# Second MLP of a three-block kernel: up products of six chunks as seven block products instead of eight

**Profiler page.** One profiled execution on the slowest core, in us unless ns is written; L12 is line 12 of the kernel. 1 busy time (PEld: TensorE's weight loads), 2 busy tenths in 40 slices (PEclk: granted clock), 3 DMA queues, 4 the chain that ended last, 5 costly groups with the idle time before them and its releaser, 6 DMA issues.

```text
span 2252.1 us, 31187 instructions
## 1 busy us (share of the span) xinstructions
PE 2160.8 (96%) x11698; PEld 1805.9 (80%) x11698; DVE 1395.8 (62%) x1868; ACT 873.3 (39%) x1318; POOL 726.2 (32%) x438
## 2 busy tenths in 40 slices
PE   6999999999999999988999999999998999899997
PEld 5777678999999998764558888888877888788885
DVE  5689845875555554545654665455337652799997
ACT  3322234232222233235644112112223534677775
POOL 0011015254444445213335444435342243111011
PEclk7999999999999999999999999999999999899999
DMA  9699942122221222200003563333231234699996
GB/s 322 200 271 279 270 160 75 48 61 64 63 75 56 75 76 66 68 29 5 6 25 87 174 241 99 95 112 99 75 94 47 66 89 178 226 398 404 405 405 249
DMA packets 254624, 328.65 MB, mean 146 GB/s; under 512 B 15022, under 2 KB 200879, under 8 KB 242231
## 3 DMA queue, kind: packets, MB, share of 16 engines
q1 hardware_dynamic: 242524, 291.67, 39.5%
q10 hardware_dynamic: 8395, 22.41, 2.5%
q0 software_dynamic: 3600, 13.11, 1.6%
HBM read 299.17 MB, written 27.98 MB: 145 GB/s over the span
## 4 chain that ended last, share of the span: by engine, by line
PE 86%; DVE 8%; DMA 3%; ACT 1%; issue 1%; POOL 1%; ACTq 0%; SPq 0%; DVEq 0%; POOLq 0%
PE acc L742 39%; PE acc L3567 8%; PE pb L3585 4%; PE acc L3026 3%; PE acc L3174 3%; PE pa L3174 3%; PE acc L3090 2%; PE pa L3301 2%; PE acc L3287 2%; PE pb L3174 2%; DMA mod_raw<-in_w_mod 2%; PE pb L3314 2%; PE pb L2968 2%; PE acc L798 2%; PE acc L780 2%; PE pa L2915 1%
## 5 line engine op out<-in xcount | busy, mean ns | idle before, releaser
L681 POOL TENSOR_TENSOR wlo<-raw,whi 128x1024 fp32r<-128x1024 f32 x154 | 375.6, 2440 | 746.5 <-ACT whi L670 712.4
L670 ACT ACTIVATE whi<-raw 128x1024 fp32r<-128x1024 f32 x164 | 172.8, 1058 | 594.7 <-PE acc L742 523.2
L742 PE MATMUL acc<-ah,whi 128*128 128x512 f32 (+1 forms) x872 | 295.4, 373 | 4.3 <-DVE sg L2511 2.6
L742 PE MATMUL acc<-al,whi 128*128 128x512 f32 (+1 forms) x872 | 290.4, 367 | 0.0
L742 PE MATMUL acc<-ah,wlo 128*128 128x512 f32 (+1 forms) x872 | 290.1, 367 | 0.0
L1174 DVE TENSOR_TENSOR expert_lo<-expert_pair,expert_hi 128x1024 fp32r<-128x1024 f32 x192 | 224.5, 1219 | 14.5 <-ACT expert_hi L1169 14.5
L2190 DVE SCALAR_TENSOR_TENSOR x<-acc,mod,x 128x512 f32<-128x512 f32 (+1 forms) x174 | 109.5, 657 | 195.0 <-PE acc L742 195.0
L1169 ACT ACTIVATE expert_hi<-expert_pair 128x1024 fp32r<-128x1024 f32 x192 | 201.4, 1059 | 63.5 <-PE acc L3567 40.0
L742 PE MATMUL acc<-hid_hi,whi 128*128 128x384 f32 (+1 forms) x696 | 209.9, 355 | 2.0 <-DVE x L2190 1.6
L742 PE MATMUL acc<-hid_lo,whi 128*128 128x384 f32 (+1 forms) x696 | 208.1, 352 | 0.0
L742 PE MATMUL acc<-hid_hi,wlo 128*128 128x384 f32 (+1 forms) x696 | 208.0, 352 | 0.0
(11 more groups left out here) (584 smaller groups left out, 4458.2 us busy)
## 6 DMA issues: line engine op xcount, KB each, us to landing
raw<-in_w_ff SPq DMA_DIRECT2D x128, 512.0 KB, 4.0
mod_raw<-in_w_mod SPq DMA_DIRECT2D x80, 512.0 KB, 7.7
expert_pair<-in_expert_w_gate SPq DMA_DIRECT2D x32, 1024.0 KB, 8.0
expert_pair<-in_expert_w_up SPq DMA_DIRECT2D x32, 1024.0 KB, 7.7
expert_pair<-in_expert_w_down SPq DMA_DIRECT2D x32, 1024.0 KB, 7.2
raw<-in_w_in SPq DMA_DIRECT2D x30, 512.0 KB, 3.9
raw<-in_conv_w_pw SPq DMA_DIRECT2D x24, 512.0 KB, 12.7
expert_rows_dram<-zero_rows ACTq DMA_DIRECT2D x1, 12288.0 KB, 39.1
```

Of the source, the lines that this page charges most:

```text
L670: e.eng.activation(whi[e.n["q"] % 2][:, :], raw[r][:, :], ACT.Copy).then_inc(S["hi_ready"], 1)
L681: e.eng.tensor_tensor(wlo[b][:, :], raw[e.n["g"] % RING][:, :], whi[b][:, :].bitcast(F32), ALU.subtract).then_inc(S["lo_ready"], 1)
L742: ins = e.eng.matmul(o, w, m, start=keys.index(key) == n, stop=len(keys) - 1 - keys[::-1].index(key) == n)
```

**Timings so far.**

- time, median of 3 runs: 2255.76 us (2254.8 to 2258.33)
- the profiled execution: time, span: 2254.09 us, 2252.1 us
- busy in the span: PE, DVE, ACT, POOL: 2160.8, 1395.8, 873.3, 726.2 us
- mean granted TensorE clock: 0.982
- chain that ended last: PE 86%, DVE 8%, DMA 3%
- MLP of layer 0; MLP of layer 1: about 390 to 860 us; 1235 to 1580 us

**Task.**

```python
def sq_relu_mlp(h, w1, w2):
    return jnp.square(jax.nn.relu(h @ w1)) @ w2      # w1: 1024 x 4096, w2: 4096 x 1024

for i in range(DEPTH):                               # DEPTH = 2
    with_ctx = i < DEPTH - 1
    ...
    hl = modulate(rms_norm(xl, norm2_g[i]), mod_l[3], mod_l[4])
    xl = xl + mod_l[5][:, None, :] * sq_relu_mlp(hl, w_ff1[i], w_ff2[i])
    if with_ctx:
        ...
```

**Modification.** Layer 1's MLP now goes through `mixed_ff` too, with token halves of 256 columns (256 to 512 and 512 to 768). The sums of token halves are kept in columns 0 to 255 of `ah`, `al` and of the first hidden buffer, which in layer 1 belong to the context and are unused. `feed_forward` and the plain `mlp` go; functions of the scheme get a `layer`. ScalarE takes over the high part of the hidden tiles in layer 1. The tables and the bias of the third block, made beside this MLP, move to other places in its order, and their two transfers from SyncE's queue to ScalarE's.

```diff
+    w_mix = [w_mix, w_mix[0:2] + [sb("w_mix_first", [P, 512], at=e_at)]]
...
-    def feed_forward(e, up, down, up_steps=0, beside=None, head=None, tail=None):
...
+    def token_halves(layer):
+
+        return (slice(0, 384), slice(384, TOK)) if layer == 0 else (slice(CTX, 512), slice(512, TOK))
+
+    def live(layer):
+
+        return slice(CTX if layer else 0, TOK)
+
+    def pair_banks(layer, pair):
+
+        half = (384, 256)[layer]
         return (pa[:, 0:half], pa[:, 512:512 + half], pbk[:, 0:half]) if pair == 0 else \
             (pbk[:, 512:512 + half], acc[1][:, 0:half], acc[1][:, 512:512 + half])
...
+    def mixed_part(layer, n):
+
+        first, second = token_halves(layer)
+        if n == 3:
+            return al_full[:, 0:4, second], ah[:, 0:4, second], al[:, 0:4, second]
+        if layer == 0:
+            return mix_full[n][:, :, :], mix_hi[n][:, :, :], mix_lo[n][:, :, :]
+        if n == 2:
+            return hid_full[0][:, :, 0:CTX], hid_hi[0][:, :, 0:CTX], hid_lo[0][:, :, 0:CTX]
+        k = slice(4 * n, 4 * n + 4)
+        return al_full[:, k, 0:CTX], ah[:, k, 0:CTX], al[:, k, 0:CTX]
...
-        load_ff(1, {"after the first chunk": prepare_loads, "after the last up": prepare_line})
+        load_mixed_ff(1, prepare_loads)
...
+        def high_of_hidden(layer, b, j, number):
+
+            act.wait_ge(S["squared"], number + FROM["squared"])
+            act.activation(hid_hi[b][:, j, live(layer)], hid_full[b][:, j, live(layer)], ACT.Copy
+                           ).then_inc(S["hid_high"], 1)
...
-        high_ff()
+
+        def line_out():
+            act.wait_ge(S["tables_ready"], 1)
+            act.dma_start(rel_t.ap(), rel_line[:, :]).then_inc(S["prep_in"], 16)
...
+        high_ff(1, line_out, line_in)
...
-        split_only(e, 64 - 2 * SPLIT_SLOTS, low)
+        low_ff(1)
...
-                TT(w_mix[1][:, :], a[:, 0:512], b[:, 0:512], ALU.subtract).then_inc(S["weights_mixed"], 1)
+                TT(w_mix[layer][1][:, :], a[:, 0:512], b[:, 0:512], ALU.subtract).then_inc(S["weights_mixed"], 1)
...
             def down(chunk, j, b):
+                if bias and isinstance(chunk, int) and (chunk, j) == (7, 0):
+                    bias()
                 plain_down(chunk, j, b)
+                if tables and isinstance(chunk, int) and (chunk, j) == (5, 0):
+                    tables()
...
-        mlp(1, 3, LATENT, {"before the last up": prepare_tables, "before the last down": prepare_bias},
-            tail=last_rows_of_second)
+        mixed_mlp(1, 3, LATENT, last_rows_of_second, prepare_tables, prepare_bias)
...
             def mixed(chunk, b):
+                if tables and isinstance(chunk, int) and chunk == 7:
+                    pe.wait_ge(S["tables_ready"], 3)
                 for pair in range(2):
-                    banks = pair_banks(pair)
+                    banks = pair_banks(layer, pair)
...
-        mlp(LATENT, 32, lambda: split_head(3, 4, 6), lambda: split_tail(4, 4, (hid_hi[1], hid_lo[1])),
-            {"before the last up": prepare_tables, "before the last down": prepare_bias})
+        mixed_mlp(1, LATENT, lambda: split_head(3, 4, 6), lambda: split_tail(4, 4, (hid_hi[1], hid_lo[1])),
+                  prepare_tables, prepare_bias)
```

More of the change, by code:

```diff
@@ L575, in pair_raw, with piece_source @@
         return raw[2 * pair + {"11": 0, "12": 0}.get(which, 1)]
-    def piece_source(k):
+    def piece_source(layer, k):
         pair, which = k // 7, PAIR_ORDER[k % 7]
         return {"11": raw[2 * pair][:, 0:512], "12": raw[2 * pair][:, 512:1024], "s1": raw[2 * pair + 1][:, 0:512],
-                "22": raw[2 * pair + 1][:, 512:1024], "s2": w_mix[0][:, :], "s3": w_mix[1][:, :],
-                "s4": w_mix[2][:, :]}[which]
+                "22": raw[2 * pair + 1][:, 512:1024], "s2": w_mix[layer][0][:, :], "s3": w_mix[layer][1][:, :],
+                "s4": w_mix[layer][2][:, :]}[which]
@@ L584, in piece_place @@
     def piece_place(e, buffers, k):
         return buffers[(e.n["q"] + k // 2) % 2][:, k % 2 * 512:k % 2 * 512 + 512]
-    def pair_banks(pair):
+    def token_halves(layer):
[4 more added lines that the diff above has]
+        half = (384, 256)[layer]
         return (pa[:, 0:half], pa[:, 512:512 + half], pbk[:, 0:half]) if pair == 0 else \
@@ L591, in pair_banks @@
             (pbk[:, 512:512 + half], acc[1][:, 0:half], acc[1][:, 512:512 + half])
[L593 to L605, removed]
+    def mixed_operand(layer, which):
+        first, second = token_halves(layer)
+        plain = {"11": (slice(0, 4), first), "12": (slice(4, 8), first), "s4": (slice(4, 8), second),
+                 "s3": (slice(0, 4), second)}
+        if which in plain:
+            k, tokens = plain[which]
+            return ah[:, k, tokens], al[:, k, tokens]
+        return mixed_part(layer, ("s1", "s2", "22").index(which))[1:]
@@ L1175, in expert_low @@
                             ).then_inc(S["expert_lo"], 1)
-    U_TOTAL = 6 + 16 + 8 + 96 - 24 + 12 + 8 + 96 + 28 + 16 + 8 + 2 * (3 + 3) + 2 * 6 + 2 + 3
+    U_TOTAL = 6 + 16 + 8 + 96 - 48 + 12 + 8 + 96 + 28 + 16 + 8 + 2 * (3 + 3) + 2 * 6 + 2 + 3
     ctx.enter_context(nc.allow_non_contiguous_dma(reason="short rows of constants"))
@@ L1241, in _, with load_mixed_ff @@
         e.n["g"] = e.n["q"] = 3 * KT
[L1243 to L1251, removed]
+        def load_mixed_ff(layer, after_first=None):
+            up, down = A["w_ff1"][layer], A["w_ff2"][layer]
             def load_four(c, b):
@@ L1271, in load_up @@
             def load_up(c, j, b):
+                if after_first and (c, j) == (1, 0):
+                    after_first()
                 load_slot(e, up[:, c * 512 + j * P:c * 512 + j * P + P], KT)
@@ L1287, in load_mixed_ff @@
                      else load_down(c, j, b), lambda: None, first_up, last_down)
-        load_mixed_ff()
+        load_mixed_ff(0)
         for i in (8, 9, 0, 1, 2, 3, 4, 5, 6, 7, 10, 11):
@@ L1505, in _, with high_of_mixed, store_zeros @@
         split_norm_act(e, 1, 3, AFFINE[1], following=2)
-        def high_ff():
-            u0 = e.n["u"]
-            split_only(e, 8, high)
+        def high_of_hidden(layer, b, j, number):
+            act.wait_ge(S["squared"], number + FROM["squared"])
+            act.activation(hid_hi[b][:, j, live(layer)], hid_full[b][:, j, live(layer)], ACT.Copy
+                           ).then_inc(S["hid_high"], 1)
+        def high_of_mixed(layer, n):
+            full, high_part, _ = mixed_part(layer, n)
+            act.wait_ge(S["mixed"], n + 1 + 4 * layer + FROM["mixed"])
+            act.activation(high_part, full, ACT.Copy).then_inc(S["mix_high"], 1)
+        def store_zeros():
             act.wait_ge(S["zeros_made"], 1)
@@ L1512, in high_ff, with high_of_plain_chunks, piece_high @@
                           zero_rows[:, :].unsqueeze(1).to_broadcast([P, LIST, D])).then_inc(S["rows_zeroed"], 16)
[L1513 to L1539, removed]
+        def high_of_plain_chunks(layer):
+            for s in range(5, 12):
+                early()
+                if s < 10:
+                    high_of_hidden(layer, 0 if s == 5 else 1, 3 if s == 5 else s - 6, 29 * layer + s - 4)
+                if 6 <= s < 9:
+                    high_of_mixed(layer, s - 6)
+                if s == 11:
+                    high_of_mixed(layer, 3)
+                if s == 8 and layer == 1:
+                    store_zeros()
+        def piece_high(layer, k):
             pair, which = k // 7, PAIR_ORDER[k % 7]
@@ L1549, in piece_high, with keep_first @@
                 landed(e, 2 * pair + (which == "22"))
-            act.activation(piece_place(e, whi, k), piece_source(k), ACT.Copy
+            act.activation(piece_place(e, whi, k), piece_source(layer, k), ACT.Copy
                            ).then_inc(S["piece_hi" if k < 13 else "hi_ready"], 1)
-        def keep_first(pair, b):
+        def keep_first(layer, pair, b):
             act.wait_ge(S["piece_done"], e.chunks(14, 7 * pair + 1) + FROM["piece_done"])
-            act.activation(hid_full[b][:, 2 * pair + 1, 0:half], pair_banks(pair)[0], ACT.Copy
+            act.activation(hid_full[b][:, 2 * pair + 1, token_halves(layer)[0]], pair_banks(layer, pair)[0], ACT.Copy
@@ L1557, in keep_first, with keep_corner @@
                            ).then_inc(S["pair_act"], 1)
-        def keep_corner(pair, b):
+        def keep_corner(layer, pair, b):
             act.wait_ge(S["piece_done"], e.chunks(14, 7 * pair + 4) + FROM["piece_done"])
-            act.activation(hid_full[b][:, 2 * pair, 0:half], pair_banks(pair)[0], ACT.Copy
+            act.activation(hid_full[b][:, 2 * pair, token_halves(layer)[0]], pair_banks(layer, pair)[0], ACT.Copy
                            ).then_inc(S["pair_act"], 1)
-        def high_of_tile(b, n):
-            act.wait_ge(S["squared"], e.chunks(4, 5 + n + 1) + FROM["squared"])
-            act.activation(hid_hi[b][:, n, :], hid_full[b][:, n, :], ACT.Copy).then_inc(S["hid_high"], 1)
```

(168 more changed lines are left out.)

7 lines of the change are left out of this document (1 added, 6 removed).

**Predicted.** TensorE was taken to set the pace in the second MLP. Per chunk 1.6 us gained and 3.1 lost, net 1.5 slower; six chunks give 9, plus perhaps 1 for mixes: 2266 us, range 2248 to 2280.

**After the run.** Change in run time: +1.6%.

The changed kernel takes 2293.34 us (median of 4 runs, 2292.14 to 2296.48) against 2256.82 us (four runs, one more than in the table above): 36.5 us slower, ratio 1.0165, 95% interval 1.0147 to 1.0182. Slower was forecast, but by 10 us.

What follows compares the result with a forecast made beforehand.

Steps and rivals of the forecast that it cites:

- the direction: Sign of the whole change: slower, chance 0.60, against 0.24 for faster and 0.16 for within 0.2%.
- The matmul saving: Second MLP's up chunks: 168 matmuls of 256 columns take 20.2 us instead of 21.8; 1.6 us gained a chunk, 9.7 in six.
- The wait for the sums: TensorE waits before the seventh product for VectorE's take, queued behind four weight sums slowed by GpSimd's splits: 2.2 us a chunk.
- The wait ahead of the first down slot: Splits by ScalarE and GpSimd end 3.5 us after they can start, two pieces last 2.9: about 0.9 us with semaphores.
- every matmul was priced at full clock: Second MLP's products: each 256-column matmul was counted at 0.120 us, 168 of them at 20.2 us a chunk.
- the mixes: Mixes of the operand on VectorE in the second MLP: perhaps 1 us lost, once.
- The strongest way named to the other side: GpSimd and VectorE interleave so TensorE never waits, keeping the 9.7 us gain: 2246 us; chance of faster 0.24.

**Why the forecast had the direction and missed the size.**

The main cause: in each of the six chunks TensorE stands still ahead of the seventh of fourteen products, for an addition of VectorE that is queued behind four sums of weights. In five chunks it stands 2.6 us, because three of the four sums must wait out a running split of GpSimd (1.65 to 1.77 us each instead of 0.69); in chunk 2, the first with the scheme, it stands 6.9 us, because the weights for these sums land late. When TensorE goes on, the next matmuls run at half clock, at least sixteen a chunk. That is 20.1 us of waiting and 10.0 us of slow matmuls by the trace. With the splits cut to an eighth, and the sums whole, these waits vanish in all chunks but the one short of weights, and 22.7 of the 36.5 us come back; with the big store moved away as well, 31.1 us come back.

- **The matmul saving, 1.6 us a chunk and 9.7 in all: right.** A chunk's products take 20.15 us where nothing waits, against 21.8 us of up slots.
- **The wait for the sums, put at 2.2 us a chunk: right in mechanism, a little short in size.** It was 2.58 to 2.66 us in five chunks. Sums that take 2.95 us with small splits beside them take 5.95 us with whole ones.
- **The wait ahead of the first down slot, put at 0.9 us a chunk: right in mechanism, a third short in size, 1.19 to 1.23 us measured.** ScalarE's copy and GpSimd's split of that slot end 3.5 us after they can start, as forecast, and two products no longer cover it.
- **The step that failed by most: every matmul was priced at full clock.** The clock was put at nothing, without a reason. Behind the wait matmuls of 256 columns started 0.213 us apart instead of 0.120, which added 1.6 us a chunk (2.1 in chunk 2) and 10.0 us in all. With matmuls that do nothing useful put in the place of the wait, the kernel was 9.4 us faster.
- **The next: the mixes, the sums of token halves on VectorE, put at "perhaps 1 us once".** The entry of the MLP, its first two up chunks and first down chunk, lost 8.0 us in waits and half clock. Ten long additions of 1.2 us each, up to 3.4 beside a split, were put into three up slots and the first down slots of VectorE, and ScalarE, which waits for them in its queue, made the next split late. With six of the ten left out the entry took 49.9 instead of 57.4 us (49.4 in the kernel before).
- **A term that was not in the sum: the weights of chunk 2.** The scheme needs two weight tiles at once where one slot at a time was enough, and they land while a store of 12.6 MB of zeros fills the transfer engines. That made one wait 6.9 us long. With the store made about 260 us earlier the wait was 2.98 us and the kernel 7.4 us faster.

Summed with the measured sizes, -9.7 + 20.1 + 10.0 + 7.2 + 8.0 gives 35.6 us, against 36.7 us in the trace of this stretch and 36.5 us between the medians. The forecast's 10 us held the waits of a steady chunk and left out the clock and most of what happens once: of the 26.5 us that it missed, 10.0 are the clock, 7.0 the entry and 4.3 the late weights of chunk 2; most of the rest is the two waits that were sized short. That the direction came out right is no luck, as the two waits alone outweigh the saving. The strongest way named to the other side, two engines interleaving well enough for no wait, did not come: beside whole splits four sums took 3 us longer.

That GpSimd's split rate sets the pace was tried and fell: with sums of only 8 columns and whole splits 20.2 us came back. That run also showed the collision by itself: an 8-column sum took 1.22 us beside a split, and 0.17 us without. What stays open is why the clock fell behind some waits and not behind others of like length.

**What to carry to other kernels.**

Before a scheme is moved to a stage whose matmuls are shorter, redo its schedule with the new product time: every chain on the helper engines keeps its length, and those that just fitted become waits on TensorE. Price a wait of TensorE with the slow matmuls that can follow it, and count VectorE operations with two SBUF inputs beside a busy GpSimd at their own time plus up to a GpSimd instruction (here 0.69 us became 1.7 beside splits of 1.3 us). Look at the first pass apart from the steady one: it holds the setup work and whatever transfer happens to run there.

**What was not expected of the hardware.**

A wait of 2.58 to 2.66 us was followed each time by sixteen matmuls at half clock, in five chunks alike, while a wait of 2.98 us in the kernel with the early store, and one of 2.15 us in the entry, were followed by matmuls at full clock; one of 2.04 us in the entry was followed by half clock. Length alone does not decide it.
